# Attention beside an expert layer: table hints on ScalarE taken out, and the weight's Exp moved by one group

### Which function is being tuned?

```python
def sb_block(q, k, v, q_pos, k_pos, bias):
    z = jnp.einsum('bqhd,bkhd->bhqk', q, k).astype(jnp.float32) * (HEAD_DIM ** -0.5)
    z = z + bias.astype(jnp.float32)[None, :, None, None]
    causal = k_pos[None, :] < q_pos[:, None]
    log_rest = jnp.where(causal, jax.nn.log_sigmoid(-z), 0.0)
    rest_after = lax.cumsum(log_rest, axis=3, reverse=True) - log_rest
    a = jnp.where(causal, jnp.exp(jax.nn.log_sigmoid(z) + rest_after), 0.0)
    return jnp.einsum('bhqk,bkhd->bqhd', a.astype(v.dtype), v)

def peer_block(xb, w_query, sub_keys, u_tab, v_tab):
...
    e = jnp.take_along_axis(cand_i, pos, axis=-1)
    gate = jax.nn.softmax(top_s, axis=-1)
    act = jax.nn.gelu(jnp.einsum('thkd,td->thk', u_tab[e], xb).astype(jnp.float32))
    return jnp.einsum('thk,thkd->td', (gate * act).astype(xb.dtype), v_tab[e])
```

### What does the change do?

The three places that name one table set for ScalarE (`preload_act_table_set("natural_log_exp_and_others")`: before a sample's Exp and Ln, and before a beat's attention work) are taken out, so that the compiler places every load. A unit's weight Exp is issued in the odd beat 5+2u instead of the even beat 6+2u ahead of the next Abs, Exp, Ln. VectorE's, TensorE's and GpSimd's instructions stay as they are.

```diff
@@ -1806,7 +1806,6 @@
             def exp_ln(b):
 
                 act.wait_ge(SV.sem, SV.at("min", b))
-                nc.scalar.preload_act_table_set("natural_log_exp_and_others")
                 SA.did(nc.scalar.activation(sw, sw, ACT.Exp), "exp")
                 act.wait_ge(SA.sem, SA.at("exp", b))
                 SA.did(nc.scalar.activation(sw, sw, ACT.Ln, bias=1.0), "ln")
@@ -1902,12 +1901,9 @@
 
             def attend(b, n):
 
-                softs, weighs = ((n - first) // 2 in range(units_of(b)) and n % 2 == 0 for first in (2, 6))
-                if (softs or weighs) and (b or n == 2):
-                    nc.scalar.preload_act_table_set("natural_log_exp_and_others")
-                if weighs:
-                    unit_weight(b, (n - 6) // 2)
-                if softs:
+                if n % 2 and (n - 5) // 2 in range(units_of(b)):
+                    unit_weight(b, (n - 5) // 2)
+                if n % 2 == 0 and (n - 2) // 2 in range(units_of(b)):
                     unit_soft(b, (n - 2) // 2)
                 if n == 2 * units_of(b) + 6:
                     act.wait_ge(value_done, unit_at(b, units_of(b)))
```

### What did one profiled run look like?

How to read it: one execution, slowest core, us unless ns; L and a number is a source line. 1 busy time by engine, 2 the same in 40 slices (tenths; PEclk the granted TensorE clock), 3 DMA queues, 4 the chain that set the end, 5 groups by cost and what they waited for, 6 DMA issues and landing times.

```text
span 3662.0 us, 52684 instructions
## 1 busy us (share of the span) xinstructions
PE 2811.8 (77%) x19164; PEld 1387.6 (38%) x19164; DVE 2586.5 (71%) x6424; ACT 1308.6 (36%) x2875; POOL 1385.6 (38%) x1205
## 2 busy tenths in 40 slices
PE   8999877678767876787677867887878776767656
PEld 4555465434224432443243334433433332323211
DVE  2477224487877787778777887798778876777775
ACT  2222111243533363335433643365336532223222
POOL 0000000144455445544554455445544545454442
PEclk9999977789878988888889888888898888878879
DMA  3122402599999999999999999999999999999998
GB/s 95 37 55 85 149 5 87 222 394 407 404 411 413 408 399 416 411 389 407 396 415 406 402 402 411 403 403 413 407 407 399 409 409 413 407 415 410 412 412 343
DMA packets 248117, 1252.96 MB, mean 342 GB/s; under 512 B 57577, under 2 KB 84497, under 8 KB 112177
## 3 DMA queue, kind: packets, MB, share of 16 engines
q0 software_dynamic: 160256, 1132.54, 76.1%
q1 hardware_dynamic: 87600, 117.05, 9.3%
HBM read 1226.61 MB, written 22.89 MB: 341 GB/s over the span
## 4 chain that ended last, share of the span: by engine, by line
PE 27%; DMA 25%; DVE 20%; issue 5%; ACT 4%; POOL 1%; another core or an unknown queue 0%; SPq 0%; DVEq 0%; ACTq 0%; POOLq 0%
DMA uv_first<-in_peer_uv,expert 14%; PE peer_y L2293 14%; DMA uv_rows<-in_peer_uv,expert 9%; PE peer_s L1981 5%; DVE uv_first L1754 5%; DVE uv_rows L1754 3%; PE scan L2086 2%; PE beside L2012 2%; DMA w_out_rows<-in_w_out 1%; ACT diag L1956 1%; DVE same L1457 1%; DVE same L1459 1%; DVE pick L1461 1%; DVE weights L1481 1%; ACT L1948 1%
## 5 line engine op out<-in xcount | busy, mean ns | idle before, releaser
L1413 POOL DMA_INDIRECT uv_first<-in_peer_uv,expert x604 | 710.0, 1175 | 1046.6 <-PE peer_y L2293 749.2
L2293 PE MATMUL peer_y<-uv_first,diag 64*64 64x512 f32 x4688 | 730.1, 736 | 391.3 <-ACT diag L1956 362.3
L1754 DVE CUSTOM_DVE_ANT_0 uv_first<-uv_first,p_h 128x1024 f32<-128x1024 f32 x604 | 729.1, 1222 | 219.3 <-DMA uv_first<-in_peer_uv,expert 211.5
L2293 PE MATMUL peer_y<-uv_rows,diag 64*64 64x512 f32 x3504 | 562.5, 751 | 290.9 <-ACT diag L1956 267.5
L1413 POOL DMA_INDIRECT uv_rows<-in_peer_uv,expert x452 | 529.1, 1171 | 652.2 <-PE peer_y L2293 570.3
L1754 DVE CUSTOM_DVE_ANT_0 uv_rows<-uv_rows,p_h 128x1024 f32<-128x1024 f32 x452 | 546.3, 1223 | 149.9 <-DMA uv_rows<-in_peer_uv,expert 137.0
L1948 ACT ACTIVATE gelu<-hidden 128x2 f32<-128x2 f32 x528 | 107.3, 203 | 1215.7 <-DVE hidden L1754 1154.2
L1956 ACT ACTIVATE diag<-p_ident,weights 128x128 f32<-128x128 f32 x1024 | 355.1, 394 | 490.3 <-DVE weights L1481 438.1
L2293 PEld LDWEIGHTS peer_y<-uv_first,diag 64*64 64x64 f32 x4688 | 179.4, 156 | 744.6 <-ACT diag L1956 508.5
L2293 PEld LDWEIGHTS peer_y<-uv_rows,diag 64*64 64x64 f32 x3504 | 136.0, 157 | 559.0 <-ACT diag L1956 380.0
L591 PE MATMUL proj<-mix,w_in_tile 128*128 128x512 f32 x672 | 295.4, 598 | 0.0
(11 more groups left out here) (410 smaller groups left out, 4009.0 us busy)
## 6 DMA issues: line engine op xcount, KB each, us to landing
w_out_rows<-in_w_out SPq DMA_DIRECT2D x50, 512.0 KB
w_in_tile<-in_w_in SPq DMA_DIRECT2D x24, 512.0 KB, 3.3
uv_first<-in_peer_uv,expert POOLq DMA_INDIRECT x604
uv_first<-in_w_query SPq DMA_DIRECT2D x8, 1024.0 KB, 6.7
uv_rows<-in_peer_uv,expert POOLq DMA_INDIRECT x452
pages_ring<-scratch_k_tiles SPq DMA_DIRECT2D x36, 192.0 KB
pages_ring<-out_v_new SPq DMA_DIRECT2D x36, 192.0 KB
scan_in<-scratch_scan_in SPq DMA_DIRECT2D x12, 480.0 KB
```

Of the source, the lines that this page charges most:

```text
L1413: pool.indirect_dma_start(out=uv(m, ALL, slice(0, 2 * D)), out_offset=None, in_=io["peer_uv"], in_offset=bass.IndirectOffsetOnAxis(ap=expe ...
L1754: nc.vector.tensor_tensor_reduce(out=uv(m, ALL, slice(0, D)), in0=uv(m, ALL, slice(0, D)), in1=h2[:, b % 2, :], scale=1.0, scalar=0.0, op0 ...
L2293: ins = nc.tensor.matmul(Y[r][rows[j], :], diag[rows[r], m % (2 * GP), rows[r]], uv(m, rows[r], slice(D + j * 512, D + (j + 1) * 512)), st ...
```

### How fast was the old version?

| | before |
|---|---|
| time, median of 3 (lowest to highest) | 3663.86 us (3661.7 to 3664.2) |
| the profiled execution: its time, its span | 3663.86 us, 3662.0 us |
| busy share PE, DVE, ACT, POOL | 77%, 71%, 36%, 38% |
| moved by DMA, mean | 1252.96 MB, 342 GB/s |
| ACT: Gelu of a group (x528), diag of an expert (x1024), mean | 203 ns, 394 ns |
| ACT: each of Abs, Exp, Ln, weight Exp of a unit (x56 each), mean | 603, 615, 615, 615 ns |

### What happened to the run time?

Change in run time: +0.68%.

| | before | after |
|---|---|---|
| median of 6 runs (lowest to highest) | 3664.0 us (3651.7 to 3669.6) | 3686.7 us (3682.1 to 3697.0) |
| ratio, 95% interval | | 1.0068 (1.0048 to 1.0089) |
| span of the profiled execution | 3662.0 us | 3686.6 us |
| ScalarE busy, instructions | 1308.6 us, 2875 | 1461.0 us, 2994 |

The change makes the kernel 22.7 us slower. That is the forecast way and inside the forecast range, but little more than a third of the 60 us that the sum gave.

What follows compares the result with a forecast made beforehand. The prediction took transfers to bound the kernel where the change acts. Its terms, 43 us for ScalarE's path, 25 for coupled limits and 5 for block 0, less 13 absorbed by the ring, gave +60 us: 3724 us, range 3680 to 3790.

Steps and rivals of the forecast that it cites:

- 119 more table loads, 153 us of ScalarE: Attention units, block 0 and samples: five loads a unit instead of two, about 119 more at 1.283 us, 153 us of ScalarE.
- Most of that falls into idle time: Stretches with attention: most of the 153 us of new loads fits where ScalarE, busy 64% and 61%, is idle.
- The pace of the rest is 10.4 us a pair: Stretches with attention: full DMA queues set the pace, 2 MB of experts a group, 10.4 us for a pair of groups.
- ScalarE's path is 11.2 us a pair: Pair beside attention: ScalarE's serial work, even group 7.0 us, odd 4.4, waiting 0.3, less 0.5 for shared loads.
- 0.8 us for each of 54 units, 43 us: Attention pairs: ScalarE's 11.2 us against the transfers' 10.4 us adds 0.8 us for each of 54 units, 43 us.
- 25 us more for two near-equal limits coupled through the ring: Attention pairs: ScalarE's and the transfers' near-equal limits, coupled through seven ring slots, add perhaps 25 us.
- 13 us less, as the ring absorbs the start of a stretch: Start of stretches with attention: the ring of slots absorbs some 13 us of the added time.
- 5 us for block 0, the attention ahead of the loop, which nothing hides: Block 0: nothing hides a table load there, so the new loads add 5 us.
- The other side: the ring hides all new loads, and TensorE gets the weights a group earlier: Attention stretches: ring hides every new load, TensorE frees slots earlier, for 3650 us; faster was given a chance of 0.06.

### Why was the prediction right in direction and too large in size?

The prediction had the change slower, at 3724 us, and the changed kernel measured 3686.7 us, +22.7 us (ratio 1.0068, 1.0048 to 1.0089) where +60 was forecast.

**The cause of the 22.7 us.** The change takes out a hint that let Abs, Exp and Ln of an attention unit, and the weight's Exp ahead of them, share one ScalarE table, and moves the weight's Exp to the group before. Two groups of expert work make a pair, and one unit of attention goes with each pair: Abs, Exp and Ln stand in its even group. There ScalarE runs from one Gelu to the next without a gap, and that burst grew from 6.22 to 6.87 us: one load more, 1.28 us, less the Exp that moved out, 0.63 us. VectorE waits for the Gelu behind the burst (2.15 us in the trace after) and then needs 4.58 us for weights, attention work and two dot products until the next Gelu can start. The parts follow each other: 6.87 + 4.58 = 11.45 us a pair, which is more than the transfers need (two groups beside attention took 11.06 us on average before, with the DMA queues 95 to 100% busy). In the first even group of a stretch the cost is larger, 2.57 us in six of the seven, as from 6.25 to 8.82 us: the hint's load had run ahead of ScalarE's wait for VectorE's logits, and the two loads in its place stand behind it.

Over the 129 groups beside attention the traces sum to +25.3 us, and the median of the runs rose by 22.7 us: 15.8 us more in the first even groups, 34.5 us more in the other 47, less 25.0 us in the remaining groups, which had slack before. What shows the burst to be the cause: with the weight's Exp put back into it and the hint still out, so that it took 7.50 us, the kernel was 1.56% slower than before. With one more load in the burst of the changed kernel (54 loads) it took 3759.2 us, 72.5 us more (69 us by the ratios to the kernel before), about the full 1.28 us for each. 95 loads in the odd groups of the old kernel and 112 loads in groups without attention cost nothing (1.0001 and 1.0006, intervals within 0.3%).

Step by step:

- *119 more table loads, 153 us of ScalarE.* Right: 119 more instructions, 152.4 us more busy. That rested on the assumption that without the hint Exp and Ln each get a table of their own; the trace shows 56 loads for each. The Trainium skill's page "ScalarE: Activation LUTs" lists in "Table sets: the hidden batching unit" one set with both, natural_log_exp_and_others, for one load instead of two. The trace of before agrees, one load of 1283 ns ahead of four activations; but in these kernels the set was only taken where the program named it.
- *Most of that falls into idle time.* Right: 152.4 us of loads cost 22.7 us. With the Exp moved and the hints kept, 54 more loads, the ratio is 0.9995.
- *The pace of the rest is 10.4 us a pair.* Wrong, and the step that made the sum too large. 10.4 us is the 4.19 MB of gathers of a pair at 402 GB/s and nothing else, but other transfers share the engines: in the stretch with the last attention block 59.78 MB were moved, of which the gathers are 56.36 MB, and 59.78 MB at 402 GB/s are the 148.8 us that its 27 groups took, 11.02 us a pair. Over all stretches the traces show 11.06 us a pair beside attention before and 10.92 us with the Exp moved and the hints kept, where the DMA queues are still 99% busy and burst and VectorE's part would allow 5.70 + 4.58 = 10.28 us. The starts of the Gelus in the trace of before would have told it. With 11.06 in place of 10.4 the term of 43 us would have been 8 us and the whole sum 25 us; that it would then have come so close is luck, as the next steps show.
- *ScalarE's path is 11.2 us a pair.* Close in number, 11.45 us measured in the steady pairs, but by luck, as the reason was wrong. The forecast added up ScalarE's own work over two groups. By that sum the kernel with the hints out and the Exp left in its old place, about 8.9 us a pair, should have been free; it took 1.56% more. What counts is the burst plus VectorE's part behind it. In the changed kernel ScalarE's odd group, 4.4 us, happens to be nearly as long as VectorE's 4.6 us, so both sums come out alike. The forecast also had no larger cost for the first group of a stretch, which is 15.8 us of the outcome.
- *0.8 us for each of 54 units, 43 us.* It measured 0.39 us a pair on average, 25.3 us over 129 groups. The average hides that the 54 even groups took 0.93 us more each, 50.3 us, and the groups between and behind them took 25.0 us less.
- *25 us more for two near-equal limits coupled through the ring.* Not seen. The attention groups rose by 25.3 us in all, and their even groups, by the loads in them, rose by more than that.
- *13 us less, as the ring absorbs the start of a stretch.* Not there: in the traces the start is where a stretch lost most. The first pair went from 10.80 to 12.92 us in the stretch with the last attention block.
- *5 us for block 0, the attention ahead of the loop, which nothing hides.* In the two traces the part from the last early key copy (625.1 and 613.4 us) to the first Gelu is 2.9 us longer after, of the size and sign forecast; one trace each.
- *The other side: the ring hides all new loads, and TensorE gets the weights a group earlier.* It didn't come. With the Exp moved and the hints kept the time is the same as before (0.9978 to 1.0012), so the kernel gains no measurable time from the earlier weights. With the hints out, the move is worth some 30 us (3714.1 to 3686.7 us, 32 us by the ratios), but through ScalarE: an Exp of 0.63 us taken out of 54 bursts is 34 us at most.

A load added in 41 odd groups of the changed kernel cost 0.8 to 0.9 us of its 1.28 (33 us by the medians, 37 us by the ratios, 31.6 us in the traces). ScalarE's and VectorE's parts are within 0.2 us of each other in a steady odd group, and there it cost 1.12 us (4.60 to 5.72 us). In the second odd group of a stretch VectorE's part is longer, 5.5 us, and the load cost 0.2 us; in the third it cost 0.75 us (4.97 to 5.72 us). So the short stretches, in which these weigh more, gave less.

What stays open: the parts of the loop without attention took 2216.1 us before and 2224.3 us after. Over all eight traces they differ by up to 10 us, but the four kernels with the Exp moved have 2221 to 2226 us and the four with it in its old place 2216 to 2220 us. Some of the 8 us may thus belong to the move; no run separates it. The part ahead of the loop differs by some 10 us between traces too: it ended at 719.9 us before and at 709.5 us in the kernel with loads added in groups without attention, whose instructions up to there are the same. From 400 to 500 us and from 500 to 600 us the mean granted clock was 0.88 and 0.63 before and 0.93 and 0.78 after, in code that the change doesn't touch.

### What carries over to other kernels?

When work is added to an engine that looks idle for a third of a stretch, don't hold the sum of its work against the period: find where in the period it has its gap, and between which two waits. A load in the gap was free 95 times; the same load between two Gelus, where a second engine waits for the later one and the first then waits for that engine, cost its 1.28 us in full. And take the pace of a stretch from the starts of its repeated instruction in the trace, not from the main stream's bytes over the rate.

A hint for a shared table belongs to the functions that stand in the tight part; if one function has to pay for a table of its own, put it where the engine waits anyway. A hint also says when the load runs: ahead of a wait for inputs it was hidden, behind it two loads made the group 2.57 us longer.

### What did the runs show of the hardware?

- A change of table cost the load and little more. In the kernel after the load of 1.28 us starts 0.65 us behind the start of an activation of 0.63 us, and the next one starts 1.30 us behind the load's start. The Trainium skill's "ScalarE: Activation LUTs" gives in "What ACT_TABLE_LOAD costs" 1283 ns for the load, which the traces agree with, and a drain of some 1380 ns on top, 2.66 us in all, which they don't: one more load in the tight part made a group 1.40 us longer (6.87 to 8.27 us). The 0.11 us over the load is an overlap that is lost: Abs starts 0.60 us behind the start of the two diagonals' 0.70 us, a load in its place 0.71 us behind it.
- The load for the next Gelu doesn't wait for the Gelu's input: with two loads in an odd group, the one for Gelu ran from 2803.51 us, and the Gelu then waited 0.87 us more for VectorE. A way back to the old table is hidden where its function is late.
- The duration is the same for every table asked for here: 1283 ns at each line.
